# Gate/up of a decoder layer: another order of ScalarE's copies within a block

**Profiler page.** The page is one execution under the profiler, slowest core; times in us unless marked ns, Lnnn a source line. Parts: engine busy times, 40 slices in busy tenths (PEclk is TensorE's granted clock), DMA queues, the critical chain, the costliest instruction groups (busy, mean ns, idle before and its releaser), DMA issues.

```text
span 1105.2 us, 12406 instructions
## 1 busy us (share of the span) xinstructions
PE 1083.0 (98%) x5094; PEld 898.8 (81%) x5094; DVE 909.5 (82%) x858; ACT 652.5 (59%) x639; POOL 57.4 (5%) x55
## 2 busy tenths in 40 slices
PE   9999999999999998999999999999999999999997
PEld 6888889987888877877887887887888788888886
DVE  6889666754666798898898898998998799998995
ACT  7666446656655565664664664655657455565553
POOL 0078000000000000000000000000000000000000
PEclk9999999999999999999999999999999999999999
DMA  8765644653445586766766757757667665555552
GB/s 330 278 232 201 201 120 137 199 174 118 143 162 191 191 304 196 244 193 232 239 196 222 243 198 245 224 194 243 205 228 237 233 210 205 190 195 206 208 192 113
DMA packets 50439, 228.55 MB, mean 207 GB/s; under 512 B 4304, under 2 KB 10192, under 8 KB 28752
## 3 DMA queue, kind: packets, MB, share of 16 engines
q1 hardware_dynamic: 47936, 213.84, 55.8%
q0 software_dynamic: 1584, 11.54, 5.6%
q10 hardware_dynamic: 864, 2.39, 0.6%
HBM read 223.56 MB, written 4.19 MB: 206 GB/s over the span
## 4 chain that ended last, share of the span: by engine, by line
PE 82%; DMA 6%; DVE 5%; issue 3%; ACT 3%; SPq 0%; DVEq 0%; ACTq 0%
PE ps L1672 61%; PE ps L1525 5%; PE ps L1527 5%; PE ps L1526 5%; DMA raw<-in_w_gu 5%; PE ps L1564 2%; ACT w_hi L739 1%; DMA d_raw<-in_w_gu 1%; DVE mix L1356 1%; DVE t_sum L1251 1%; DVE ps L1369 1%; PE ps L1612 1%; PE ps L1789 1%; PE ps L1790 1%; PE ps L1791 1%
## 5 line engine op out<-in xcount | busy, mean ns | idle before, releaser
L1672 PE MATMUL ps<-w_hi,xp_hi 128*128 128x512 f32 x396 | 156.1, 394 | 3.0 <-DVE t_lo L1266 3.0
L966 DVE TENSOR_TENSOR w_lo<-raw,w_hi 128x2048 fp32r<-128x2048 f32 (+2 forms) x42 | 87.3, 2078 | 86.6 <-ACT w_hi L490 86.6
L1672 PE MATMUL ps<-w_hi,xp_lo 128*128 128x512 f32 x396 | 154.3, 390 | 0.0
L1672 PE MATMUL ps<-w_lo,xp_hi 128*128 128x512 f32 x396 | 154.2, 389 | 0.0
L747 ACT ACTIVATE t_hi<-t_sum 128x2048 fp32r<-128x2048 f32 x44 | 84.4, 1917 | 90.9 <-DVE t_sum L1256 90.9
L830 ACT ACTIVATE w_hi<-raw 128x2048 fp32r<-128x2048 f32 (+1 forms) x44 | 79.2, 1800 | 77.6 <-DMA raw<-in_w_dn 77.6
L1672 PE MATMUL ps<-w_hi,xo_hi 128*128 128x512 f32 x292 | 113.8, 390 | 0.0
L1672 PE MATMUL ps<-w_hi,xo_lo 128*128 128x512 f32 x292 | 113.6, 389 | 0.0
L1672 PE MATMUL ps<-w_lo,xo_hi 128*128 128x512 f32 x292 | 113.6, 389 | 0.0
L1266 DVE TENSOR_TENSOR t_lo<-t_sum,t_hi 128x2048 fp32r<-128x2048 f32 x44 | 100.8, 2290 | 12.0 <-ACT t_hi L747 12.0
L490 ACT ACTIVATE w_hi<-raw 128x2048 fp32r<-128x2048 f32 (+2 forms) x42 | 73.0, 1739 | 49.5 <-DMA raw<-in_w_out 25.8
(11 more groups left out here) (294 smaller groups left out, 2471.0 us busy)
## 6 DMA issues: line engine op xcount, KB each, us to landing
raw<-in_w_gu SPq DMA_DIRECT2D x77, 1024.0 KB, 4.9
raw<-in_w_dn SPq DMA_DIRECT2D x44, 1024.0 KB, 4.9
raw<-in_w_i SPq DMA_DIRECT2D x21, 1024.0 KB, 4.9
raw<-in_w_out SPq DMA_DIRECT2D x16, 1024.0 KB, 5.2
raw<-in_w_in SPq DMA_DIRECT2D x12, 1024.0 KB, 5.1
d_raw<-in_w_gu SPq DMA_DIRECT2D x11, 1024.0 KB, 4.9
d_lo<-in_w_gu POOLq DMA_DIRECT2D x11, 1024.0 KB, 9.1
raw<-in_w_in SPq DMA_DIRECT2D x8, 576.0 KB, 3.8
```

Of the source, the lines that this page charges most:

```text
L966: nc.vector.tensor_tensor(w_lo[n % 4][:, 0:k, 0:c], raw[n % 4][:, 0:k, 0:c], w_hi[n % 4][:, 0:k, 0:c].bitcast(F32), ALU.subtract).then_inc ...
L1672: mm = nc.tensor.matmul(out, x, wt, start=start and j + m == 0, stop=stop and 3 * j + m == n - 1, skip_group_check=resumed)
```

**Timings so far.**

| what | value |
|---|---|
| time, median of 3 | 1105.73 us (1103.37 to 1108.94) |
| the profiled execution | 1107.73 us, its span 1105.2 us |
| TensorE busy | 1083.0 us (98%), granted clock 0.995 |
| DVE busy | 909.5 us (82%) |
| ScalarE busy | 652.5 us (59%) |
| TensorE waiting for DVE's line L1369 (425 to 950 us) | 8.3 us, 6 times, longest 1.9 us |
| load of one chunk, raw<-in_w_gu, issue to landing | median 4.9 us |
| accumulating transfer, d_lo<-in_w_gu, issue to landing | median 9.1 us |
| nine block periods in turn, from chunk 7 to chunk 7 | 43.8, 42.2, 43.2, 42.0, 43.8, 42.0, 43.7, 42.3, 44.0 us |
| TensorE busy in such a period | mean 42.04 us |
| DVE busy in such a period | mean 39.30 us |

**Computes.**

```
h = rms_norm(x, ffn_norm)                       # x: 256 tokens x 2048
return x + (silu(h @ w_gate) * (h @ w_up)) @ w_down   # D_FF = 5632, float32
```

**Modification.** In a block that is neither first nor last, ScalarE's order was, with "b" for a chunk's own high part and "t" for that of its sums: 3, d_hi, 4b, negated copy, 4t, 5b, 5t, 6, next 0b, product bank copy, next 0t, next 1, two gates, next 2b, next 2t. It becomes: d_hi, negated copy, 4b, 4t, 5b, 5t, 6, product bank copy, next 0b, next 0t, next 1, two gates, next 2b, next 3, next 2t. The two copies of hidden units stay around what comes first in the block. In the first block d_hi and the negated copy come one place later, around chunk 5's "t". No other engine's program changes.

```diff
                     q = p + AHEAD
-                    if q == BY_DMA:
-                        if last:
-                            down_hi(0, "b")
-                        else:
-                            prep_hi(i, FB, "b")
-                    elif q == FB:
-                        if last:
-                            down_hi(0, "t")
-                        else:
-                            prep_hi(i, FB, "t")
-                    elif last and q > FB:
+                    if last and q >= FB:
                         down_hi(q - FB)
-                    elif q in SUMS:
-                        prep_hi(i, q, "b")
-                        if p == (2 if first else 1):
-                            apart_negated(i)
-                        prep_hi(i, q, "t")
-                    else:
-                        prep_hi(i, q)
-                    if first and p == 0:
+                    elif first and p == 0:
+                        prep_hi(i, 3)
                         root(nx2, 1, D)
                     elif p == 0:
+                        apart_hi(i)
                         keep_hidden(i, (1,))
-                    if p == (1 if first else 0):
+                        apart_negated(i)
+                    elif first and p == 2:
+                        prep_hi(i, 5, "b")
                         apart_hi(i)
+                        prep_hi(i, 5, "t")
+                        apart_negated(i)
+                    elif p == FB - 1:
+                        prep_hi(i, FB + 2, "b")
+                        prep_hi(i, FB + 3)
+                        prep_hi(i, FB + 2, "t")
+                    elif q != BY_DMA:
+                        prep_hi(i, q)
```

**After the run.** Run time went up by 1.2%.

| | before | changed |
|---|---|---|
| median | 1104.55 us (1102.08 to 1108.94, 4 runs) | 1117.47 us (1114.09 to 1121.42, 4 runs) |
| the profiled execution | 1107.73 us, span 1105.2 us | 1114.09 us, span 1111.5 us |

The ratio is 1.0117, 95% interval 1.009 to 1.0144: the change makes the kernel slower by 1.2%. The profiled execution of the changed kernel was its fastest one, and that of the kernel before (1107.73 us) lies above its kernel's median, so that the two profiles lie only 6.3 us apart where the medians differ by 12.9 us.

The account below looks back on a forecast made before the run. TensorE was taken to bound gate/up, busy about 42.0 us per block. Waits of 5 to 16 us for chunk 5 against 8.3 us saved gave a near tie, 2 us slower: 1107 us, 8 times in 10 within 1098 to 1113.

Parts of the forecast that it names:

- The transfer moves 3 us forward: ScalarE's negated copy ends near 574.1 instead of 577.1, so chunk 7's accumulating transfer starts 3 us sooner.
- Chunk 5's load becomes as slow as chunk 6's was: Meeting the transfer, chunk 5's load takes 8 to 9.5 us; TensorE waits 0.5 to 1.6 us in each of ten blocks.
- Chunk 6's load then lands one to two us sooner: With the transfer earlier, chunk 6's load lands sooner, removing most of TensorE's 8.3 us of product bank waits before chunk 7.
- Sum: Over ten blocks, 5 to 16 us lost at chunk 5 against 8.3 us saved: near tie, likeliest 2 us slower.
- Chunk 3's early high part and the earlier product bank copy buy nothing: Chunk 3's part fills ScalarE's idle time, DVE reaching it at 571.67 either way; the copy is done 2 us before use.
- Strongest way to the other side: Chunk 5's load keeps below 8 us, the waits vanish, about 1098 us; faster by over 0.5% had chance 0.24.

**Why the prediction was wrong.**

The kernel became slower by 1.2% (12.9 us between the medians) because chunk 7's accumulating transfer, which ScalarE's negated copy releases, now starts 0.3 to 0.8 us ahead of chunk 5's load. That load takes 6.9 to 11.4 us in place of 4.6 to 5.0 us, DVE gets chunk 5's sums too late, and TensorE waits for their low part in most blocks. The proof is the changed kernel with nothing altered but a hold on that transfer, to about where it was: 1099.87 us, 0.35% faster than the kernel before (1103.45 us on the same chip). Without the transfer, both orders of ScalarE run at 1098.1 and 1094.5 us.

- *The transfer moves 3 us forward.* Right: in the block compared it started 2.2 us ahead of chunk 6's load before the change, and 5.2 us ahead of it after (572.94, 578.17). The prediction put the transfer inside chunk 6's load, but it had started those 2.2 us ahead of it.
- *Chunk 5's load becomes as slow as chunk 6's was, 8 to 9.5 us, and TensorE waits 0.5 to 1.6 us for it in each of ten blocks, 5 to 16 us.* Right in kind and within its bounds in sum: 12.0 us in nine waits behind the first block. Single waits were larger than bounded, up to 2.5 us, and 3.5 us in a second profile, because the load took up to 10.4 and 11.4 us; the step from load to wait held, as TensorE waited for whatever the load took above 7.9 us.
- *Chunk 6's load then lands one to two us sooner, which takes away most of the 8.3 us of waits for the product banks.* This is the first of two steps that failed. The transfer was taken as a block of 9.1 us that is moved as a whole. It shares the DMA engines with the load that it now meets, and became longer: 11.6 us in the median. Where chunk 6's load was still on the chain it took 9.3 to 9.5 us, against 8.3 to 9.7 us before. Counted from ScalarE's first gate ahead of the block, it landed after 29.4 us (587.43 after 558.02), in the kernel before after 29.2 us (588.79 after 559.59). 3.8 us of product bank waits stayed behind the first block, out of 8.3 us. That they fell at all is not owed to chunk 6: a wait for chunk 5 comes first in the block and delays TensorE's arrival at chunk 7 (in the block compared it waited 0.65 us for chunk 5 and then 0.33 us for the product banks, where before it waited 1.22 us for these). With the negated copy moved by one place alone there were even ten such waits instead of six, 10.0 us, and the kernel was 0.48% slower, although chunk 5's load was hardly touched.
- *Sum: 5 to 16 us lost against most of 8.3 us gained, a near tie at 1107 us, at most 1113 us.* The same terms came to 12.0 us lost against 4.5 us gained in the blocks behind the first, and 1.3 us gained in the first block: 6.2 us more waiting in the first profile, 6.5 us in the second. That alone would be 1111 to 1112 us, still inside the range. What took the time out of it was put at nothing in the sum, and is the second step that failed: what a wait costs beyond its own length. Each costs about 0.25 us more than is listed, and the kernel has twice as many (14 or 15 in place of 7). And a wait of TensorE of about 2 us or more can be followed by some 4 us at the lower clock: after one of 2.3 us in the first profile of the changed kernel the granted clock was 0.63 and 0.52 in the two stretches of 2 us that followed (721.5 to 725.5 us), which cost 1.6 us. The first profile of the changed kernel has one such drop, its second three, the kernel before two, after waits of 3.0 and 1.9 us. So in the second profile the waits are 6.5 us and the span 10.0 us above before.
- *Chunk 3's early high part and the earlier product bank copy buy nothing.* Nearly so for the blocks behind the first, where each block takes 42.0 us with either order once there is no transfer. What was not looked at is the first block: there the new order makes the high part of chunk 5's sums ahead of the negated copy, and TensorE's wait of 3.0 us for them fell to 0.5 us, at the price of 1.2 us for the product banks at chunk 7. That gain of 1.3 us is part of why the changed order with the transfer held comes out ahead of the kernel before; the larger part is 2.8 us less waiting in the later blocks and clock drops that did not come.
- *Strongest way to the other side: chunk 5's load keeps below 8 us and the waits vanish, 1098 us.* It did not happen in most blocks: the load kept below 8 us in one of ten blocks, and in two of ten in the second profile, and there TensorE did not wait for it. The time is near the 1099.87 us of the held transfer, but there chunk 5's load is quick and that of chunk 6 still slow.

On sharing, the Trainium skill, in "DMA: Bandwidth & Descriptors", section "Issuing engines are not separate DMA queues", says that transfers issued by ScalarE, SyncE and GpSimd run on the same 16 DMA engines and interleave whoever started them. The traces agree: both partners get longer when they meet, the load from 4.7 to 8.5 us in the block compared, and the transfer from 9.1 to 11.6 us in the median.

On the clock, the Trainium skill, in "TensorE: Matmul & The Clock Gate", section "HAM oscillation — how this bites in real kernels", describes a kernel that waits for data between bursts of matmuls and starts each burst throttled. The two profiles of the changed kernel agree in part: behind waits of 2.3 us in the first and of 3.5, 2.3 and 2.2 us in the second the granted clock was near 0.5 for up to 4 us, but the longest wait of the first, 2.5 us, was followed by no drop, and neither were the waits shorter than 2 us.

**What to carry to other kernels.**

A copy that releases a DMA is placed by where that DMA meets the loads, not by where its engine has room: ask which load is released within a microsecond or two of it, and how much slack that load's reader has. A slow transfer and a load that overlap both get longer, so do not credit a move with the transfer's old duration; here a start 3 us sooner lost 1.2% and one 1.4 us later 1.5%, and a start 2.0 to 2.8 us behind the release of chunk 5's load and as much ahead of chunk 6's was the best of those tried. If the position matters, tie the transfer to an event by a wait of its own, so that the order of another engine's copies can be changed freely.

**What was not expected of the hardware.**

- A 1 MB load takes 4.6 to 5.5 us in these blocks when there is no accumulating transfer. Released 0.3 to 0.5 us behind the transfer's start it took 6.9 to 9.0 us (twelve loads), 0.6 to 0.8 us behind it 9.8 to 11.4 us (eighteen), 2.0 to 2.8 us behind it 7.5 to 9.7 us (twenty), and 3.3 to 3.6 us behind it still 8.1 to 9.5 us (ten). Released anywhere from 0.6 to 2.8 us behind, these loads landed 10.1 to 12.2 us after the transfer's start, so that the landing goes by that start more than by the load's own release.
- A load that was released 1.1 to 1.5 us ahead of the transfer took only 4.9 to 6.0 us, though the two overlap for most of it. Why the one that comes second suffers so much more was not tested.
- Time is lost on both sides of a narrow place: with the same order of ScalarE and the transfer starting 2.4 us ahead of chunk 6's load the kernel took 1099.9 us (0.35% less than the kernel before), with 0.8 us ahead of it 1122.6 us (1.5% more), and with 5.2 us ahead of it, just ahead of chunk 5's, 1116.0 us (0.9% more).
- A wait of TensorE of 1.9 us was enough to be followed by up to 4 us at a lower granted clock, which cost 1.6 us (in the kernel before, and in the one with the transfer held longer). Its length does not decide alone: with the negated copy moved by itself, a wait of 3.0 us in the first block was followed by a granted clock of 1.00, where the same wait in the kernel before was followed by 0.50.
